# Reordering the start, the crowded slots and the end of a hybrid decoder layer: x tiles behind weight pieces, one root per row block, bf16 copy ahead of the recurrence

**Profiler page.** How to read it: one execution, slowest core, us unless ns; L and a number is a source line. 1 busy time by engine, 2 the same in 40 slices (tenths; PEclk the granted TensorE clock), 3 DMA queues, 4 the chain that set the end, 5 groups by cost and what they waited for, 6 DMA issues and landing times.

```text
span 778.8 us, 11566 instructions; the slowest of 8 cores (763.5 to 778.8 us)
## 1 busy us (share of the span) xinstructions
PE 667.1 (86%) x3384; PEld 301.1 (39%) x3384; DVE 459.1 (59%) x583; ACT 384.3 (49%) x559; POOL 245.2 (31%) x254
## 2 busy tenths in 40 slices
PE   7657579997997997989989787588899999999982
PEld 3223234443443443433434333233444444444430
DVE  3152463878586675785767868666633564454453
ACT  3323525565564663663666576355624345434341
POOL 3342202436244353353354331455515000000000
PEclk9678779999999998998999999899999999999997
DMA  8960003534536435345373645641292652123111
GB/s 205 213 155 1 0 1 97 98 88 88 103 123 123 136 83 136 80 96 124 92 162 78 157 102 162 192 124 53 62 238 91 164 158 83 59 84 105 58 55 58
DMA packets 52284, 83.47 MB, mean 107 GB/s; under 512 B 9760, under 2 KB 31136, under 8 KB 51504
## 3 DMA queue, kind: packets, MB, share of 16 engines
q1 hardware_dynamic: 42176, 62.95, 27.0%
q0 software_dynamic: 10048, 19.78, 15.4%
HBM read 81.10 MB, written 30.24 MB: 143 GB/s over the span
## 4 chain that ended last, share of the span: by engine, by line
PE 47%; DVE 20%; issue 13%; ACT 12%; DMA 5%; POOL 1%; DVEq 1%; ACTq 0%; SPq 0%; POOLq 0%
PE psg L542 15%; PE psg L453 15%; PE psg L565 7%; DVE xb L960 6%; PE psg L517 3%; DMA ring<-w_in 3%; DVE xb L954 3%; DVE mixB L968 2%; ACT L700 2%; ACT th L700 2%; PE psg L576 2%; ACT bxb L686 2%; PE psg L477 2%; DMA xrow<-x_p 2%; DVE cvh L937 1%
## 5 line engine op out<-in xcount | busy, mean ns | idle before, releaser
L453 PE MATMUL psg<-uT,ring 128*128 128x512 bf16 x1024 | 256.5, 404 | 31.7 <-DMA ring<-w_in 12.2
L453 PEld LDWEIGHTS psg<-uT,ring 128*128 128x128 bf16 x1024 | 102.2, 102 | 169.3 <-issue 69.3
L1168 POOL TENSOR_TENSOR T<-maskb,w_sb 128x1152 bf16<-128x1152 bf16 x32 | 70.7, 2212 | 116.0 <-PE psg L486 114.3
L517 PE MATMUL psg<-uT,ring 128*128 128x512 bf16 x256 | 60.5, 386 | 17.7 <-DVE cvN L983 10.3
L1175 POOL TENSOR_TENSOR asq<-aa 128x512 f32<-128x512 f32 x32 | 35.7, 1116 | 122.0 <-ACT aa L724 122.0
L686 ACT ACTIVATE bxb<-psg 128x512 bf16<-128x512 f32 x32 | 42.1, 1325 | 51.8 <-PE psg L453 51.8
L486 PE MATMUL psg<-vI,T 128*128 128x512 bf16 x288 | 67.5, 378 | 0.0
L565 PE MATMUL psg<-wpg_sb,h1T 128*128 128x512 bf16 (+1 forms) x272 | 61.5, 379 | 2.3 <-ACT h1T L778 2.3
L928 DVE SCALAR_TENSOR_TENSOR vch<-th,psg 128x512 bf16<-128x512 f32 x32 | 21.9, 684 | 70.2 <-ACT th L700 70.2
L542 PE MATMUL psg<-wo_sb,mixB 128*128 128x512 bf16 x256 | 60.5, 379 | 0.0
L542 PE MATMUL psg<-wo_sb,cvN 128*128 128x512 bf16 x240 | 57.0, 379 | 0.0
(11 more groups left out here) (173 smaller groups left out, 1060.0 us busy)
## 6 DMA issues: line engine op xcount, KB each, us to landing
ring<-w_in POOLq DMA_DIRECT2D x40, 256.0 KB, 6.0
xrow<-x_p SPq DMA_DIRECT2D x16, 512.0 KB, 20.1
cscr<-stage SPq DMA_DIRECT2D x32, 256.0 KB
cvN<-cscr SPq DMA_DIRECT2D x8, 1024.0 KB, 11.2
cvh<-x_p SPq DMA_DIRECT2D x16, 512.0 KB, 4.6
y_p<-cvh SPq DMA_DIRECT2D x16, 512.0 KB, 3.5
vscr<-vch SPq DMA_DIRECT2D x8, 512.0 KB, 2.8
vI<-vscr SPq DMA_DIRECT2D x32, 128.0 KB
```

The source lines that it names most:

```text
L453: i = pe.matmul(ps[:], lhsT=w[:, kc * 128:(kc + 1) * 128], rhs=uT[:, kc, nt * TN:(nt + 1) * TN], start=(kc == 0), stop=(kc == 7))
L517: i = pe.matmul(ps[:].rearrange("p (n q) -> p n q", q=128), lhsT=slot_of(32 + c)[:, kc * 128:(kc + 1) * 128], rhs=uT[:, kc, :].rearrange(" ...
L1168: pool.tensor_tensor(out=T[i_ % 2][:].rearrange("p a (b c) -> p (a b) c", c=32), in0=maskb[:].unsqueeze(1).to_broadcast([128, 36, 32]), in ...
```

**Starting point.**

| | us |
|---|---|
| three runs | 774.38, 774.93, 813.93; median 774.93 |
| profiled run, whole | 780.37 |
| span of its slowest core (7) | 778.8, mean granted TensorE clock 0.940 |
| spans of cores 0 to 6 | 768.1, 764.6, 777.2, 763.5, 769.0, 765.7, 765.7 |
| TensorE busy on core 7 | 667.1 (86%) |

**Reference program.**

```
u  = rmsnorm(x) * g_norm
z  = u @ w_in                      # 5 parts of 1024: a_val, a_glu, a_gate, b_x, b_gate
v  = causal_dwconv31(a_val * sigmoid(a_glu))          # group A
v  = silu(layernorm(v)) * silu(a_gate)
xb = causal_dwconv4(b_x)                              # group B
r, i = sigmoid(xb @ w_r), sigmoid(xb @ w_i)           # 8 heads of 128
a  = exp(-8 r softplus(-lam));  h_t = a_t h_(t-1) + sqrt(1 - a_t^2) i_t xb_t
yb = h * silu(b_gate)
h  = x + concat(v, yb) @ w_out
h  = h + (p @ w_pe) * sigmoid(h @ w_pg);  y = rmsnorm(h) * g_final
```

**Change tried.**

- SyncE issues row blocks 8 to 11 of x only when weight piece 4 has landed, 12 to 15 when piece 5 has.
- Every row block gets its own root; VectorE scales all rows, and GpSimd none. Squares, scaling and transposes of tile t+1 are spread over slot t in the same way for t = 0, 1, 2; the first two transposes stand ahead of bg(u), the other two behind it, and gates(u) behind them. The last tile is now prepared in slot 2 in full.
- GpSimd: pieces 6 and 7, the mask and tap transfers and the second wri and diag_b come after the roots of tile 1; taps(0) and taps(1) move from ahead of slot 0 to slot 3.
- VectorE: in the crowded slots and from 28 on, conv_half of the early convolution stands ahead of lru(u-2) (HALF_FIRST). In slot 2 lru(0) stands right ahead of bg_silu. In slot 31 bg_silu and the variance come ahead of lru(29).
- TensorE and ScalarE in slot 31: bg ahead of the last statistics. Slots 28 and 29 use the th buffers for tanh of b_gate, 30 and 31 the thg buffers.
- End: center(2) and center(3) ahead of the first gated; in the loop center(n) with gated(n-4), where it was center(n-2).

```diff
+HALF_FIRST = [len(LATE_AT[u]) > 0 or u >= 28 for u in range(NU)]
-        return thg[u % 2] if u < NU - 2 else th[u % 2]
+        return th[u % 2] if u in (NU - 4, NU - 3) else thg[u % 2]
@@ tensor
-                if u == NU - 1:
-                    stats(NU - 1)
                 for j, (c, nt) in enumerate(A1_AT[u]):
...
-                    if u == 2:
-                        turn_x(12 + 2 * j)
-                        turn_x(13 + 2 * j)
-                        if j == 1:
-                            turn_xs()
+                if u < 3:
+                    turn_x(4 * u + 4)
+                    turn_x(4 * u + 5)
...
                 inproj(32 + u // 4, u % 4, ("bg", u), e_bg)
-                if u < 2:
-                    turn_x(4 * u + 4)
-                    turn_x(4 * u + 5)
+                if u == NU - 1:
+                    stats(NU - 1)
+                if u < 3:
+                    turn_x(4 * u + 6)
+                    turn_x(4 * u + 7)
+                if u == 2:
+                    turn_xs()
                 if BG_FIRST[u]:
                     gates(u)
@@ scalar: tanh_bg and the slot loop
-                if u >= NU - 2:
+                if u in (NU - 4, NU - 3):
                     act.wait_ge(v_v, NU)
+                elif u >= NU - 2:
+                    act.wait_ge(v_mixB, u - 3)
...
+                if u < 3:
+                    square_x(4 * u + 4)
+                    if u > 0:
+                        square_x(4 * u + 5)
                 for j, (c, nt) in enumerate(A1_AT[u]):
                     tanh_glu(c, nt)
                     if u < 4 and j == 0:
                         xb_bias(u)
-                    if u == 0:
-                        square_x(4 + 2 * j)
-                        square_x(5 + 2 * j)
-                    if u == 1 and j == 0:
-                        for k in range(8, 12):
-                            square_x(k)
+                    if u < 3 and j == 0:
+                        if u == 0:
+                            square_x(5)
+                        square_x(4 * u + 6)
+                        if u > 0:
+                            square_x(4 * u + 7)
+                if u == 0:
+                    square_x(7)
+                if u == 2:
+                    square_xs()
@@ vector: the slot loop
+                    if u < 3:
+                        pre_row(4 * u + 4 + 2 * j)
+                        pre_row(4 * u + 5 + 2 * j)
+                if u < 3:
+                    uT_scale(4 * u + 4)
+                    uT_scale(4 * u + 5)
+                if u == 2:
+                    pre_row_s()
+                if HALF_FIRST[u]:
+                    for i_ in EARLY_AT[u]:
+                        conv_half(i_)
-                if u >= 2:
+                if 3 <= u < NU - 1:
                     lru(u - 2)
-                for i_ in EARLY_AT[u]:
-                    conv_half(i_)
+                if not HALF_FIRST[u]:
+                    for i_ in EARLY_AT[u]:
+                        conv_half(i_)
                 if not BG_FIRST[u]:
                     b_first(u)
+                if u == 2:
+                    lru(0)
                 bg_silu(u)
...
             lru(NU - 1)
+            center(2)
+            center(3)
...
-                if n - 2 < NU:
-                    center(n - 2)
+                if n < NU:
+                    center(n)
                 gated(n - 4)
@@ gpsimd
-            def root_x(k, n, R, done):
+            def root_x(k, R=128):
...
-            load_wri(0)
-            for n in range(3, RING):
+            for n in range(3, 6):
                 cast(n)
             pool.wait_ge(d_id, 16)
             pool.wait_ge(d_c2, 32)
             diag_b(0)
+            load_wri(0)
+            for k in range(4, 8):
+                root_x(k)
+            for n in range(6, RING):
+                cast(n)
...
-            pre_rows(1)
-            pool.wait_ge(d_mask, 48)
-            taps(0)
-            taps(1)
             for u in range(NU):
+                if u == 3:
+                    pool.wait_ge(d_mask, 48)
+                    taps(0)
+                    taps(1)
...
                 if u < 2:
-                    pre_rows(u + 2)
+                    for k in range(4 * u + 8, 4 * u + 12):
+                        root_x(k)
+                    if u == 1:
+                        root_x(16, NS)
@@ sync
             load_x(1)
+            sp.wait_ge(d_cast[4], 16)
             load_x(2)
+            sp.wait_ge(d_cast[5], 16)
             load_x(3)
```

More of the change, by code:

```diff
@@ L376, in build_nc @@
                                         "y", "smp", "stA2"))
-        p_zero, p_xn, p_T, p_dB, p_mul, p_smp, p_a2, p_rs, p_ry = (sem("p_" + n) for n in ("zero", "xn", "T", "dB", "mul", "smp", "a2", "rs", "ry"))
+        p_zero, p_T, p_dB, p_mul, p_smp, p_a2, p_rs, p_ry = (sem("p_" + n) for n in ("zero", "T", "dB", "mul", "smp", "a2", "rs", "ry"))
         block = es.enter_context(nc.Block())
@@ L803, in _ @@
                     xb_bias(u)
-                if u == NU - 1:
-                    act.wait_ge(e_stat, NU)
-                    act.activation(out=mean_i[:], in_=psS[0][:], func=AF.Copy).then_inc(a_mean, 1)
-                    act.activation(out=m2_i[:], in_=psS[0][:], func=AF.Square).then_inc(a_msq, 1)
+                if u < 3:
+                    square_x(4 * u + 4)
+                    if u > 0:
+                        square_x(4 * u + 5)
                 for j, (c, nt) in enumerate(A1_AT[u]):
@@ L823, in _ @@
                 tanh_bg(u)
+                if u == NU - 1:
+                    act.wait_ge(e_stat, NU)
+                    act.activation(out=mean_i[:], in_=psS[0][:], func=AF.Copy).then_inc(a_mean, 1)
+                    act.activation(out=m2_i[:], in_=psS[0][:], func=AF.Square).then_inc(a_msq, 1)
                 if BG_FIRST[u]:
@@ L827, in _ @@
                     bx_copy(u + 1)
[L828 to L831, removed]
                 for i_ in LATE_AT[u]:
@@ L1042, in _ @@
                         xb_half(u)
[L1043 to L1048, removed]
-                    for k in range(4 * u + 4, 4 * u + 7):
-                        pre_row(k)
-                if u >= 2:
+                    if u < 3:
[10 more added lines that the diff above has]
+                if 3 <= u < NU - 1:
                     lru(u - 2)
-                for i_ in EARLY_AT[u]:
-                    conv_half(i_)
+                if not HALF_FIRST[u]:
+                    for i_ in EARLY_AT[u]:
+                        conv_half(i_)
                 if not BG_FIRST[u]:
                     b_first(u)
+                if u == 2:
+                    lru(0)
                 bg_silu(u)
-                if u < 2:
-                    uT_scale(4 * u + 4)
-                    uT_scale(4 * u + 5)
+                if u < 3:
+                    uT_scale(4 * u + 6)
+                    uT_scale(4 * u + 7)
+                if u == 2:
+                    uT_scale_s()
+                if u == NU - 1:
+                    dve.wait_ge(a_msq, 1)
+                    dve.tensor_tensor(out=m2_i[:], in0=psS[1][:], in1=m2_i[:], op=ALU.subtract).then_inc(v_var, 1)
+                    lru(NU - 3)
                 if BG_FIRST[u]:
                     b_first(u)
-                if u < 2:
-                    uT_scale(4 * u + 6)
-                    uT_scale(4 * u + 7)
-                if u == 1:
-                    for k in range(12, 15):
-                        pre_row(k)
-                    pre_row_s()
                 for i_ in LATE_AT[u]:
@@ L1202, in root_y @@
                                    op=ALU.pow).then_inc(p_ry, 1)
-            def pre_rows(t):
-                k = 4 * t + 3
-                root_x(4 * t, 4, 128, 2 * t + 8)
-                if t == NT - 1:
-                    root_x(16, 1, NS, 2 * NT + 8)
-                pool.wait_ge(p_rs, 2 * t + 8)
-                pool.wait_ge(d_x[k], 16)
-                if t >= 2:
-                    pool.wait_ge(e_utr, k - 7)
-                pool.tensor_scalar(out=xn16[k % 8][:], in0=xrow[k][:], scalar1=rstd[:, k:k + 1], scalar2=None, op0=ALU.mult).then_inc(p_xn, 1)
             def pre_cast(k):
```

37 lines of the change are left out of this document (11 added, 26 removed).

**Effect.** Run time went down by 4.1%.

| | before | after |
|---|---|---|
| median, us | 774.7 | 743.0 |
| profiled run, whole | 780.37 | 740.9 |
| spans of cores 0 to 7 | 763.5 to 778.8, slowest core 7 | 736.9, 732.3, 739.3, 734.6, 734.9, 734.0, 737.6, 735.0, slowest core 2 |
| TensorE busy, slowest core | 667.1 (86%) | 645.9 (87%) |

In some executions, whatever the kernel, the cores of one die or of both show a lower granted clock and take some per cent longer; medians and ratios from here on leave these out. The ratio of the times is 0.9586, 95% interval 0.9562 to 0.9610: 32 us gained. The forecast was 735, the range 719 to 755. Core 7, for which the sum was made, came out at 735.0 where the sum said 734.1; core 2 is the slowest now.

The account below looks back on a forecast made before the run. TensorE was taken as the bound, standing still or at half clock in the first three slots, crowded slots and scan's end. Core 7: 778.8 - 23.9 - 18.8 - 2.0 = 734.1; plus 1.6, less 1.5: 735, range 719 to 755.

Parts of the forecast that it names:

- The start: First three slots: earlier weight pieces, single roots and reordered preparation gain 23.9 us on core 7, bounds 10 and 28.
- rival (d): First slots: squares stay late behind tanh_glu in ScalarE's order; start gains only 15 us, time 744; chance 0.10.
- "stays on VectorE's path": Slot 2: recurrence of unit 0 remains among VectorE's work, costing 3.3 to 4.3 us; slot 2 gains 1.7.
- "cores at 763 to 768 gain some 21": First slots on the faster cores: gain some 21 us there, bringing them to 731 to 736 with the other terms.
- The crowded slots: Slots with two conv_a: stats waits and slow matmuls behind them go, 18.8 us on core 7, bounds 3 and 22.
- Rival (b): Crowded slots: later recurrence delays bank release, TensorE waits in the next slot; gain only 3 us, 751; chance 0.09.
- (c): Seven slots with the copy first: the recurrence becomes the bound, losing 32 us; time 791; chance 0.03.
- Slots 28 to 31 and centring: End of scan: reordering gains 4.5 us (bounds 0, 7), centring four ahead costs 2.5 (1.4 to 3); net 2.0.
- Rival (a): First slots: bytes, not order, bind; pieces stay near 4.5 us apart, start gains 10, time 749; chance 0.13.

Follow-up runs that it names:

- the copy alone: Kernel before, with only the early convolution's square and bf16 copy moved ahead of the recurrence (slots 8, 12, 16, 20, from 28 on): 759.9 us.

**Why the prediction was right, and where it was not.**

**The start.** bx(1) at 43.5 was forecast, 42.9 came on core 7: 16.4 us gained for 15.7. Slot 1 took 19.3 us (18.6), a gain of 5.8 for 6.5. The chain piece, tanh, square, root, row, uT_scale was the right one, and the single roots were needed in it (bx(1) 4.0 us later without them). The last square of tile 1 ended near 35.0 on core 7, so rival (d) had no part in it, and the squares of rows 8 to 11 did not wait for x (on core 0 these rows land at 37.0 to 43.8, the squares begin at 48.3). One step was wrong: I gave the earlier pieces to the hold-back alone and priced nothing for GpSimd's new order. Without the hold-back bx(1) comes at 44.6 instead of 43.4 in the mean; it takes the old order as well to bring it to 51.4. That the two overlap cost the forecast nothing, since both were in the change: here the number was right for half a reason. (The 1.9 us for a transfer at full engines is slightly off too: 24 of them in 48 us are 2.0 each.)

Slot 2, from bx(2) to the first inproj of slot 3, took 32.3 us, where before took 31.6 and 29.9 was forecast: 0.7 lost where I had 1.7 gained. From bx(2) to bx(3) 26.9 us became 26.2: that lru(0) "stays on VectorE's path" was priced at 3.3, but not that the tanh behind it waits for its last instruction and gates(2) for that, 4.4 us and a further group at half clock. The 1.4 us lost behind bx(3) are that clock: bx(3) takes 3.57 us for 1.89 and the sixteen matmuls behind it 4.40 for 3.62, while the wait of 0.96 us that before had there is gone. From TensorE's next wait of over 1 us (ended at 131.22 in before, at 109.76 in after) to lru(4) both take 34.8 us, so the taps that moved to slot 3 cost nothing. Sum 21.5 for 23.9, inside the bounds of 10 and 28.

**The other cores** are where the step failed: "cores at 763 to 768 gain some 21" in the start. Before, bx(1) stood at 52.1 to 55.0 on the other seven cores and at 59.2 on core 7 alone; in after all lie between 41.9 and 44.8. So seven cores gained 15.0 us up to lru(4) in the mean. I read the start from the one core that was 4 to 7 us late. (In the profile of the copy alone, which has the old start, core 7 was again the latest, 58.5 against 52.7 to 56.9; why is not known.) It did little harm, since the crowded slots gave these cores 15.4 in the mean, for which I had taken core 3's 9. Core 3 itself gave 9.7: the reading that a late piece hides the second half there was right for core 3, but a gain near 9 held for that core alone.

**The slowest core.** It was to end near 735 and is at 739.3, because core 2 waits 11.1 us for weight pieces in the scan against core 7's 6.6. In before core 7 had the fewest of them behind 100 us (4.7, the others 8.3 to 12.6), and the forecast carried its share to all eight; the maximum over eight cores lies above the sum for one.

**The crowded slots.** 21.7 for 18.8: the waits went (15.2 to none in these slots), as foreseen, and the mis-sized term is the clock. I counted 0.9 us of slower matmuls behind each wait, 3.6 in all; the mean of all 829 inproj matmuls of the stretch fell by 8 ns, 6.6 us. Counted over everything that TensorE does from lru(4) to lru(26), by the distance from one start to the next (0.22 us at full clock, 0.43 at half), 49 steps were slow before and 8 after, worth 8.3 us. With 15.2 of waits, less 1.9 of longer waits for pieces, this comes to 21.6. On the other seven cores the same count gives 9.2 us of stats waits, 4.4 of clock and 3.0 of shorter waits for pieces in the mean, less about 1 us elsewhere; no edit aimed at the pieces, and that part may be luck. Rival (b), the wait with a new owner, had no sign in any profile, and neither did (c).

**Slots 28 to 31 and centring.** 4.4 for 4.5, though the copy ahead of lru(28), which I named among the reasons, brings nothing by itself there. The second pair of centres cost 3.3 for 2.5, above my bound of 3, and gate(5) waits 11.0 where I gave 6 to 9. I counted the two centres, 1.2 us together, too high (0.7 to 1.5 each), and left out what they release: GpSimd's multiplications, which slow VectorE by 2.1 us. That centring is not in the loop of the gates was right (0.74 against 0.75).

**From spans to the median.** I took 1.5 us off because the median of before lay 5.4 under its profiled run. In after it lies 2.1 above it (743.0 and 740.9). Of the 8 us by which the forecast was low, 4.3 come from the slowest span and 3.6 from this correction.

**Rival (a)**, bytes and not order, was worth more than it seemed for another reason than I gave. With both means out the pieces stand 4.2 to 4.6 us apart and bx(1) comes at 51.4, just as I priced it (about 51); the time is then 749.9, for which (a) gave 749. It did not come true since the new order and the hold-back each clear the queue.

**Open:** why the waits for weight pieces in the scan differ from core to core (3.4 to 11.1 us on the cores of after) and from run to run; no experiment addressed them. Open too are which part of the change in slots 28 to 31 brings the 4.7 us, and which of GpSimd's later transfers clear the queue.

**What to carry to other kernels.**

Read a stall on every core before you price its removal: a profile is that of the slowest core, which may have something that the others don't. If two parts of a change may clear the same bottleneck, take out each alone and both together, as each alone shows nearly nothing. A long instruction chain put ahead of a short one on VectorE costs its consumers the whole chain: look for what frees a buffer at its end.

**What the runs showed of the hardware.**

A weight piece issued at the same moment (19.8 and 20.0 us) took 24.0 us with eight more row blocks of x in flight beside it and 12.8 without, while the DMA engines were full from 20 to 40 us in both kernels (shares of 1.02 and 1.06 on core 0).

VectorE's subtraction of the mean (centre, both inputs in SBUF) takes 0.68 us alone. When one of GpSimd's multiplications began before it and still runs, it does not take a fixed time more: it ends 0.55 to 0.57 us behind the end of GpSimd's instruction, in each of the 18 such pairs on core 2 of after (cores 0 and 7 show the same), and so takes up to 1.75 us. The gated product, which has one input in PSUM, took 0.69 us in all 18 cases of the same kind. One pair, after, core 2:

```profile
453.95 1.26 POOL L1211 TENSOR_TENSOR cvN<-cvN,rnat 128x512 f32<-128x512 f32 x1 [0.76 <-DVE cvN L973]
454.27 1.49 DVE L973 TENSOR_TENSOR cvN<-cvN,mnat 128x512 f32<-128x512 f32 x1
```

GpSimd ends at 455.21, VectorE at 455.76.

The granted clock stayed full through waits of about 1 us (0.89 us at 413.63, eight matmuls in 1.89 us behind it) and through a wait of 3.12 us for a piece (167.80, also 1.89), but was low behind the 4.4 us of slot 2 and for some of the first dozen matmuls of bx(1) and of bx(2) on all cores (24 matmuls took 6.78 and 7.03 us on core 7). Behind 2.54 us at 216.62 eight matmuls took 3.16. The length of the last wait alone does not tell which of the two it will be.
